# Half sums on VectorE and single-block transposes at the exit of a mixer

## The edit

The half sums are added by VectorE into a column of its own. x2 is formed in five parts (blocks 0, 1, 2-3, 4-5, 6-7) rather than four of two blocks; the first three splits stand between the parts on VectorE. The transposed blocks lie in PSUM banks of one, two, two and three blocks, where they were in four of two. There are ten warm-up products rather than twelve. VectorE's products with the gain are waited for each by itself. GpSimd's steps are ordered by other semaphores.

```diff
-WARM_X2 = 12
+WARM_X2 = 10
...
+X2_PLACE = ((2, 0), (3, 0), (3, 1), (4, 0), (4, 1), (5, 0), (5, 1), (5, 2))
+X2_LAST = (0, 2, 4, 7)
+X2_PARTS = ((0, 1), (1, 2), (2, 4), (4, 6), (6, 8))
...
         def x2_turned(k):
-            return ps[:, T_BANKS["x2t"][k // 2], k % 2 * P:(k % 2 + 1) * P]
+            b, i = X2_PLACE[k]
+            return ps[:, b, i * P:(i + 1) * P]
+
+        def x2_group(k):
+            return next(n for n, last in enumerate(X2_LAST) if k <= last)
...
                     for k in range(DT):
-                        act.wait_ge(x2_pairs, k // 2 + 1)
+                        act.wait_ge(x2_pairs, x2_group(k) + 1)
                         a = act.activation(x2g[:, 0, k, :], x2_turned(k), ACT.Copy, scale=g2_pre[:, k:k + 1])
                         a.then_inc(x2_hi, 1)
-                    act.wait_ge(x2_done, 4)
+                    act.wait_ge(x2_done, len(X2_PARTS))
...
-                def gain(name, g, n):
-
-                    for i in (0, 1):
-                        dve.wait_ge(sq_tok, n + i + 1)
-                        cols = slice(i * CH, (i + 1) * CH)
-                        dve.tensor_tensor(mixed[:, cols], ps[:, T_BANKS[name][i], :], g[:, cols], ALU.mult).then_inc(gained, 1)
-                    dve.wait_ge(gained, n // 3 * 2 + 2)
+                def add_half_sums(i, n):
+                    dve.wait_ge(sq_tok, n + 2)
+                    dve.wait_ge(tok_half, i + 1)
+                    dve.tensor_scalar(tok_ms[:, 3:4], tok_sq[:, n + 1:n + 2], tok_ms[:, i:i + 1], None, ALU.add)\
+                        .then_inc(tok_ms_done, 1)
+
+                def gain(name, g, n, i):
+
+                    dve.wait_ge(sq_tok, n + i + 1)
+                    cols = slice(i * CH, (i + 1) * CH)
+                    dve.tensor_tensor(mixed[:, cols], ps[:, T_BANKS[name][i], :], g[:, cols], ALU.mult).then_inc(gained, 1)
...
-                    gain("mix", g_mix_post, 0)
+                    gain("mix", g_mix_post, 0, 0)
+                    add_half_sums(0, 0)
+                    gain("mix", g_mix_post, 0, 1)
                     dve.wait_ge(tok_r_done, 1)
-                    for n in range(4):
-                        cols = slice(n * 2 * P, (n + 1) * 2 * P)
+
+                    def x2_part(n):
+                        k0, k1 = X2_PARTS[n]
+                        dve.wait_ge(gained, 1 if k1 <= DT // 2 else 2)
+                        cols = slice(k0 * P, k1 * P)
                         dve.scalar_tensor_tensor(out=x2[:, cols], in0=mixed[:, cols], scalar=tok_r[:, 0:1], in1=x1[:, cols],
                                                  op0=ALU.mult, op1=ALU.add).then_inc(x2_done, 1)
-                    for k in range(DT):
-
-                        dve.wait_ge(x2_hi, k // 2 * 2 + 2)
-                        a = dve.scalar_tensor_tensor(out=x2g[:, 1, k, :], in0=x2_turned(k),
-                                                     scalar=g2_pre[:, k:k + 1], in1=x2g[:, 0, k, :].bitcast(F32),
-                                                     op0=ALU.mult, op1=ALU.subtract)
-                        a.then_inc(x2_lo, 1)
+
+                    def x2_split(k):
+
+                        dve.wait_ge(x2_hi, X2_LAST[x2_group(k)] + 1)
+                        dve.scalar_tensor_tensor(out=x2g[:, 1, k, :], in0=x2_turned(k),
+                                                 scalar=g2_pre[:, k:k + 1], in1=x2g[:, 0, k, :].bitcast(F32),
+                                                 op0=ALU.mult, op1=ALU.subtract).then_inc(x2_lo, 1)
+
+                    x2_part(0)
+                    x2_part(1)
+                    x2_part(2)
+                    x2_split(0)
+                    x2_part(3)
+                    x2_split(1)
+                    x2_split(2)
+                    x2_part(4)
+                    for k in range(3, DT):
+                        x2_split(k)
...
-                    gain("out2", g2_post, 3)
+                    gain("out2", g2_post, 3, 0)
+                    add_half_sums(2, 3)
+                    gain("out2", g2_post, 3, 1)
                     dve.wait_ge(tok_r_done, 3)
                     for n in (0, 1):
+                        dve.wait_ge(gained, 3 + n)
...
                     pool.wait_ge(sq_tok, n + 1)
                     m = tok_ms[:, i:i + 1]
-                    step(pool.tensor_scalar(m, tok_sq[:, n:n + 1], f * RMS_EPS, None, ALU.add))
+                    pool.tensor_scalar(m, tok_sq[:, n:n + 1], f * RMS_EPS, None, ALU.add).then_inc(tok_half, 1)
                     if two:
-                        pool.wait_ge(sq_tok, n + 2)
-                        step(pool.tensor_tensor(m, m, tok_sq[:, n + 1:n + 2], ALU.add))
+                        pool.wait_ge(tok_ms_done, i // 2 + 1)
+                        m = tok_ms[:, 3:4]
+                    else:
+                        pool.wait_ge(tok_half, i + 1)
                     pool.tensor_tensor(tok_r[:, i:i + 1], m, neg_half[:, 0:1], ALU.pow).then_inc(tok_r_done, 1)
...
                     begin("x2t")
                     for k in range(DT):
-                        pe.wait_ge(x2_done, k // 2 + 1)
+                        pe.wait_ge(x2_done, next(n for n, (_, k1) in enumerate(X2_PARTS) if k < k1) + 1)
                         mm = pe.transpose(x2_turned(k), x2[:, k * P:(k + 1) * P], ident[:, :])
-                        if k % 2:
+                        if k in X2_LAST:
                             mm.then_inc(x2_pairs, 1)
                     end(mm, "x2t")
```

More of the change, by code:

```diff
@@ L335, in layer_program @@
          smax_done, exp_done, dve_order, sq_tok, gained, zeroed, w_exp, coef_ready, o_scaled, mix_hi, mix_lo, tok_r_done,
-         x2_done, x2_pairs, first_half, x2_hi, x2_lo, sil2_done, h2_done, h2T_hi, h2T_lo, result, pool_order) = (
+         x2_done, x2_pairs, first_half, x2_hi, x2_lo, sil2_done, h2_done, h2T_hi, h2T_lo, result, tok_half, tok_ms_done) = (
             sem(n) for n in (
@@ L343, in layer_program @@
                 "coef_ready o_scaled mix_hi mix_lo tok_r_done x2_done x2_pairs first_half x2_hi x2_lo sil2_done h2_done "
-                "h2T_hi h2T_lo result pool_order").split())
+                "h2T_hi h2T_lo result tok_half tok_ms_done").split())
         N_CONST = 5
@@ L1567, in _ @@
                 pool.dma_start(g2_post[:, :], io["g_ffn2_post"].to_broadcast([P, D])).then_inc(row2_in, 16)
[L1569 to L1574, removed]
                 def token_scale(i, n, two, f):
```

## The computation

```python
def rmsnorm(x, g):
    y = x * lax.rsqrt(jnp.mean(x * x, axis=-1, keepdims=True) + RMS_EPS)
    return y * g

def swiglu(h, w_gate, w_up, w_down):
    return (jax.nn.silu(h @ w_gate) * (h @ w_up)) @ w_down

mix = jnp.concatenate([a_pool, a_attn], axis=-1) @ w_out      # (1, 1024, 1024)
x = x + rmsnorm(mix, g_mix_post)                              # x2 in the kernel
x = x + 0.5 * rmsnorm(swiglu(rmsnorm(x, g_ffn2_pre), w2_gate, w2_up, w2_down), g_ffn2_post)
```

## Where the time went without the edit

| what | value |
|---|---|
| time, median of 3 | 696.61 us (694.58 to 697.44) |
| the profiled execution's own time | 695.99 us |
| its span, slowest core (6) | 694.3 us; the others 689.7 to 693.7 us |
| mean granted TensorE clock, core 6 | 0.993 |
| busy share of the span, core 6 | PE 98%, VectorE 72%, ScalarE 50%, GpSimd 15% |
| chain that ended last | PE 91%, DMA 4%, VectorE 2%, issue 1%, ScalarE 1% |
| mean DMA rate | 152 GB/s, 105.28 MB in all |

### One profiled run, no edit

The page is one execution under the profiler, slowest core; times in us unless marked ns, Lnnn a source line. Parts: engine busy times, 40 slices in busy tenths (PEclk is TensorE's granted clock), DMA queues, the critical chain, the costliest instruction groups (busy, mean ns, idle before and its releaser), DMA issues.

```text
span 694.3 us, 12502 instructions; the slowest of 8 cores (689.7 to 694.3 us)
## 1 busy us (share of the span) xinstructions
PE 678.7 (98%) x4096; PEld 643.4 (93%) x4096; DVE 501.2 (72%) x709; ACT 344.9 (50%) x525; POOL 102.0 (15%) x94
## 2 busy tenths in 40 slices
PE   6999999999999999999999999999999999999996
PEld 6999999999999999999999999999888888888874
DVE  3679998878887887888624235764977545898884
ACT  5955344243244234364633333543654635887772
POOL 1013231131131122100100111422002000000000
PEclk9899999999999999999999999999999999999999
DMA  8412222222222222134565444445863076999991
GB/s 219 162 32 95 78 76 78 92 77 76 90 79 77 76 80 80 39 122 140 174 203 190 137 139 128 146 152 173 298 223 133 19 255 189 335 339 316 336 353 57
DMA packets 35806, 105.28 MB, mean 152 GB/s; under 512 B 4304, under 2 KB 4368, under 8 KB 35616
## 3 DMA queue, kind: packets, MB, share of 16 engines
q1 hardware_dynamic: 34560, 101.07, 44.4%
q10 hardware_dynamic: 592, 2.19, 1.1%
q0 software_dynamic: 592, 1.23, 0.9%
HBM read 103.60 MB, written 0.52 MB: 150 GB/s over the span
## 4 chain that ended last, share of the span: by engine, by line
PE 91%; DMA 4%; DVE 2%; issue 1%; ACT 1%; SPq 0%; POOL 0%; DVEq 0%; POOLq 0%; ACTq 0%
PE ps L1611 28%; PE ps L1613 27%; PE ps L1612 27%; DMA raw<-weights_dram 3%; PE ps L1804 3%; DMA plain_raw<-weights_dram 1%; PE ps L1810 1%; DVE slot L957 1%; PE ps L1904 1%; PE ps L1916 1%; PE ps L1682 1%; PE ps L1892 0%; PE ps L1679 0%; PE ps L2016 0%; PE ps L1765 0%
## 5 line engine op out<-in xcount | busy, mean ns | idle before, releaser
L957 DVE TENSOR_TENSOR slot<-raw,slot 128x1024 fp32r<-128x1024 f32 x138 | 163.8, 1224 | 82.8 <-ACT slot L559 82.4
L1611 PE MATMUL ps<-x_ops,op 128*128 128x344 f32 x564 | 180.7, 320 | 0.0
L1612 PE MATMUL ps<-x_ops,op 128*128 128x344 f32 x564 | 180.5, 320 | 0.0
L1613 PE MATMUL ps<-x_ops,op 128*128 128x344 f32 x564 | 180.4, 320 | 0.0
L559 ACT ACTIVATE slot<-raw 128x1024 fp32r<-128x1024 f32 x138 | 142.3, 1059 | 45.6 <-DMA raw<-weights_dram 40.1
L1611 PE MATMUL ps<-h,slot 128*128 128x344 f32 x336 | 107.7, 321 | 0.8 <-DVE h L1078 0.6
L1613 PE MATMUL ps<-h,slot 128*128 128x344 f32 x336 | 107.5, 320 | 0.0
L1612 PE MATMUL ps<-h,slot 128*128 128x344 f32 x336 | 107.3, 319 | 0.0
L1611 PEld LDWEIGHTS ps<-x_ops,op 128*128 128x128 f32 x564 | 106.0, 188 | 0.2 <-issue 0.2
L1613 PEld LDWEIGHTS ps<-x_ops,op 128*128 128x128 f32 x564 | 105.9, 188 | 0.0
L1612 PEld LDWEIGHTS ps<-x_ops,op 128*128 128x128 f32 x564 | 105.8, 188 | 0.0
(11 more groups left out here) (221 smaller groups left out, 975.1 us busy)
## 6 DMA issues: line engine op xcount, KB each, us to landing
raw<-weights_dram SPq DMA_DIRECT2D x138, 512.0 KB, 8.1
op_raw<-weights_dram SPq DMA_DIRECT2D x80, 256.0 KB, 2.8
x_raw<-xT_dram SPq DMA_DIRECT2D x8, 344.0 KB, 11.6
x1T<-xT_dram SPq DMA_DIRECT2D x8, 344.0 KB, 4.5
band<-band_dram ACTq DMA_DIRECT2D x1, 1280.0 KB, 5.4
plain_raw<-weights_dram SPq DMA_DIRECT2D x2, 512.0 KB, 11.6
plain_raw<-weights_dram SPq DMA_DIRECT2D x2, 256.0 KB, 3.9
g_mix_post<-g_mix_post_dram ACTq DMA_DIRECT2D x1, 512.0 KB, 7.5
```

The source lines that it names most:

```text
L957: dve.tensor_tensor(unit(u, 1), raw(u), unit(u, 0).bitcast(F32), ALU.subtract).then_inc(lo_dve, 1)
L1611: pe.matmul(acc, s[0], m[0], start=first, stop=False)
L1612: pe.matmul(acc, s[0], m[1], start=False, stop=False)
L1613: return pe.matmul(acc, s[1], m[0], start=False, stop=last)
```

## Forecast, written ahead of the run

It took the chain at the mixer's exit, TensorE waiting for x2, to hold the kernel. The 0.9 us later gate product vanishes in a 1.6 us weight wait, leaving 0.15 us saved at the end: 696.5 us, range 694.9 to 698.3 us.

## Measured

New time over old: 1.0176, so slower.

The kernel after took 707.79 us (median of 5, 706.45 to 727.68), the kernel before beside it 694.64 us (693.64 to 697.44). The ratio is 1.0176, with a 95% interval of 1.0149 to 1.0203: 13 us slower. The prediction had been worked out from 696.61 us, the median of the first three of the five executions before. Medians take all executions; ratios leave out those in which one die was over 1% slower at a lower clock or the time over 1.5% above the fastest; and on two later occasions, where cores 4 to 7 had a mean clock of 0.81 to 0.85 in every execution of every kernel, only the spans of cores 0 to 3 are compared, without three executions in which these lost the clock as well.

A forecast was written before the change was run, and what follows sets the result against it.

The forecast's parts named there:

- gaps between the transposes: On TensorE at the mixer's exit: in the slower case, gaps cost a second delay like the weight stream's 0.9 us.
- case for a slower end: VectorE's late splits free weight buffers later, shifting the stream 0.9 us, and transpose gaps cost a second such delay: 698.3 us.
- The saving from the half sums: Moving one addition from GpSimd to VectorE saves about 0.15 us at the mixer's exit and again behind the last product.
- The delay of the gate product: At the second FFN's start, the last transposes wait for x2's fifth part behind three splits: gate product 0.9 us later.
- The delay is taken up by the wait for weights: In the second FFN, TensorE's 1.6 us wait for a late weight unit absorbs the 0.9 us, leaving 0.7 us of wait.
- No change that can be measured: Whole kernel: only 0.15 us saved at the end, about 696.5 us; chance of staying within 0.5% 0.93.

## Looking back

### Why the prediction was wrong

**Main cause.** The measured 13 us (707.79 us to 694.64 us, ratio 1.0176) are a lower granted clock of two cores in the second FFN. In the traced execution cores 0 and 1 were at 0.81 from 600 us to the end, with 0.26 us from one matmul to the next where it is 0.23 us at full clock; from the first gate product to the last product core 1 took 105.5 us, 10.3 us more than the slowest core before. With the 1.6 us by which the second FFN starts later that is 11.9 us, and the spans differ by 11.8 us. The other six cores ended at 691.2 to 695.3 us, before all eight did at 689.7 to 694.3 us. That the time consists of this clock loss is shown for the traced execution; the other four have pairs of cores with the same mean clock, about 0.966, but no trace.

What brought the loss stays open. It stood in all five executions of the changed kernel on that occasion and, by their times of at most 697.44 us, in none of the five of the kernel before, which the rates seen later would make unlikely. But the changed kernel run again on another occasion took 697.85 us beside 697.69 us (ratio 1.0011, 0.9995 to 1.0027), with the same idle stretches of TensorE and the same late start of the second FFN. There the kernel before lost clock on some pair or die in 6 of 25 executions, the changed one in 2 of 10, and the mean clocks of these pairs, 0.953 to 0.957 in the kernel before, aren't those of the result; the one that was traced had lost the clock in the first FFN, which the change doesn't touch. So neither the idle stretches nor the delay bring the loss by themselves; whether the change makes it likelier isn't known.

**The clock was no term of the sum.** The prediction forecast 696.5 us from delays and waits, at one clock throughout, and gave "gaps between the transposes" less than a microsecond in its case for a slower end. This is the step that failed: two cores at 0.81 took 10.3 us more for the second FFN, and no term stood for it. A second, small loss of clock does come from the change. With idle stretches of 0.35, 0.60 and 0.75 us ahead of and between the transposes, 5 of 8 cores went to half the clock for about 3.4 us at the start of the second FFN, 4 of 8 when it was run again, and 3 of the 4 that could be compared a third time. With the stretches filled by warm-up products and the same delay, none of 8 did, and none did there in the kernel before. By the Trainium skill, "TensorE: Matmul & The Clock Gate", section "What's actually happening", an idle TensorE is at 1.2 GHz and a busy one at 2.4 GHz; the 0.50 in the rows is that level. On average over the cores it cost 1.0 us of the span (693.3 us to 692.3 us with the stretches filled), about what the prediction's case for a slower end had given to the gaps.

**The saving from the half sums.** The prediction took 0.15 us off, at the mixer and once more at the end, for an addition of two half sums moved from GpSimd to VectorE. The opposite was measured: VectorE's addition starts 0.37 us after the accumulator read, GpSimd's had started 0.35 us after it, and the result then crosses back to GpSimd. The power begins 0.73 us after the read (0.68 before), x2 1.50 us after it (1.38 before). At the end the last step begins 1.47 us after the read, before 1.34 us. The term is 0.12 us of loss each time.

**The delay of the gate product.** The direction and the mechanism were right: all eight transposes stand ahead of it, and the last pair waits for a part of x2 that stands behind three splits. The size was not: forecast 0.9 us, measured 1.6 us (5.36 us to 3.73 us). The sum had added VectorE's durations and one wait of 0.4 us for ScalarE; in the trace VectorE waits twice, 0.36 and 0.17 us, and a part of x2 that stands alone takes 0.47 us and not 0.4, so that from the first part to the end of the last 3.3 us pass and not 3.0. The half sums add 0.27 us against the forecast, and from the end of the last part to the gate product 0.57 us pass and not 0.3. With all parts ahead of the splits the time from the read to the gate product fell to 3.9 us.

**The delay is taken up by the wait for weights.** This held in part. TensorE waited 0.5 to 2.8 us for a late unit on seven of eight cores before; in the changed kernel the wait is gone on all eight (0.2 and 0.8 us are left on two cores when it is run again), with the delay alone and the stretches filled it is 0.2 to 0.7 us on six, and the delay alone made no difference in the time that can be measured: ratio 1.0004 (0.9988 to 1.0020). On the mean span of a core it shows as 0.8 us of 1.6. The prediction had looked at the wait of one core, 1.6 us. Three others had less (none, 0.5 and 0.7 us), and what a wait doesn't take up is passed on: by these waits an estimated 0.5 us per core, and 0.12 us more at the end. On the two occasions on which the cores compared had short stretches at 0.81, less was taken up: there the kernel with the delay alone cost a core 1.7 and 2.8 us, and these two causes were not separated.

**"No change that can be measured"** was so when both kernels were run again, and not in the measurement that it was made for, which fell outside the range by 9.5 us.

### What to carry to other kernels

Steps put in between on a busy engine to have the first piece sooner help only if what waits downstream can start with that piece: here the first product stood behind all eight transposes, and splits between the parts made the first product 1.5 us later for nothing. Where TensorE waits in short pieces, look at the granted clock after them, core by core, before counting them as harmless; dummy products in the pieces kept the clock here, at a gain of 1.0 us per core that the time of the slowest core didn't resolve. A difference of 2% that sits on two cores with a clock of their own isn't a difference of the program until it has come back with the same kernels at another time: look at each core's clock and span before explaining any time.

### What the runs showed of the hardware

- The granted clock has a third value, 0.81, beside the two levels, that the same program meets in some executions and not in others: on a pair of cores or on a die, for 12 to 16 us in the second FFN, for some 160 us in the first FFN, or for 105 us to the end. The Trainium skill, "TensorE: Matmul & The Clock Gate", section "Seeing it yourself", tells of a peak-current limit of 81.2% that takes the whole die once three of its cores run dense matmuls and is held while the load lasts. The value agrees, and on two of the four occasions cores 4 to 7 had it for most of the kernel (mean clock 0.84). The rest doesn't agree in the other executions: with dense matmuls on all eight cores the kernel before had mean clocks of 0.992 to 0.999, cores 0 and 1 were at 0.81 while 2 and 3 of their die kept 1.00, and core 5 went back from 0.81 to 1.00 near 178 us with TensorE busy throughout.
- At 0.81 a 512-column matmul followed the one before after 0.26 us, at 1.00 after 0.23 us: 13% more, less than the clock's 23%.
- Idle stretches as short as 0.35, 0.60 and 0.75 us between transposes were followed by half the clock on about half of the cores; a single one of 1.7 us was so on one core of four, and in the kernel before one wait for weights of 2.04 us was, on core 0, while one of 2.8 us on core 4 was not.
